# A convolution module between two projections: the weights' rounded copy made by ScalarE, and eight taps instead of six on the side path

## The edit

For all tiles of this projection but the first two, ScalarE now writes the whole `Wh` (one copy of 128x2048) instead of GpSimd. It does so for tile t+2 in its turn for tile t, ahead of that turn's other work. GpSimd waits for it and makes `Wl` alone. ScalarE makes the products of taps 0 to 7, and starts the accumulators with taps 8 and 9; VectorE is left with taps 10 to 30. The eighth product uses the buffer of the third, once GpSimd has added that. GpSimd's seven additions of a pair stand in three parts: two behind the split of the next b tile, three behind the next a tile, two behind the next z tile. GpSimd's and ScalarE's loops over this projection are unrolled. One line is not shown: the new flag `rounded_by_act` is false for every other projection.

```diff
@@ -1166,11 +1166,11 @@
     return s
 
 
-def seg_tiles(eng, seg, peel=False):
+def seg_tiles(eng, seg, peel=False, unroll=False):
 
 
     q = len(seg.phases)
-    if seg.after:
+    if seg.after or unroll:
         for j in range(seg.rounds * q):
             yield seg.base + j, (seg.base + j) // 2, (seg.base + j) % 2, j // q, j % q
         return
@@ -1192,13 +1192,13 @@
...
-                                    "taken asked made rounded")
+                                    "taken asked made rounded whole")
-    split_done, multiplied, staged, posted, taken, asked, made, rounded = weight_sems[4:]
+    split_done, multiplied, staged, posted, taken, asked, made, rounded, whole = weight_sems[4:]
@@ -1338,14 +1338,17 @@
         def seg(g):
             full, rem = divmod(g.rows, P)
             parts = [(P, slice(0, full))] + ([(rem, slice(full, full + 1))] if rem else [])
-            for t, turn, slot, i, p in seg_tiles(pool, g, peel=g.beside is not None):
+            for t, turn, slot, i, p in seg_tiles(pool, g, peel=g.beside is not None, unroll=g.rounded_by_act):
                 pool.wait_ge(landed[slot], landed_value(g, slot, i, p))
                 pool.wait_ge(multiplied, t + 1)
                 pool.sem_inc(taken, 1)
-                for rows, k in parts:
-                    pool.tensor_scalar(st.Wh[0:rows, slot, k, 0:g.width], st.raw_slot(slot)[0:rows, k, 0:g.width],
-                                       1.0, 1.0, ALU.mult, ALU.mult)
-                pool.drain()
+                if g.rounded_by_act and t - g.base >= SLOTS:
+                    pool.wait_ge(whole, t - g.base - SLOTS + 1)
+                else:
+                    for rows, k in parts:
+                        pool.tensor_scalar(st.Wh[0:rows, slot, k, 0:g.width], st.raw_slot(slot)[0:rows, k, 0:g.width],
+                                           1.0, 1.0, ALU.mult, ALU.mult)
+                    pool.drain()
                 for rows, k0, k1 in [(P, k, min(k + 2, full)) for k in range(0, full, 2)] + \
                         ([(rem, full, full + 1)] if rem else []):
                     k = slice(k0, k1)
@@ -1413,11 +1416,20 @@
             act.activation(ph.halves[0][:, ds(i * 4 + 2 * p, 2), :], st.stage[:, p, :, :],
                            ACT.Copy).then_inc(rounded, 1)
 
+        def round_weights(g, t, slot):
+            j = t - g.base + SLOTS
+            if j < g.rounds * len(g.phases):
+                act.wait_ge(landed[slot], landed_value(g, slot, *divmod(j, len(g.phases))))
+                act.wait_ge(multiplied, t + SLOTS + 1)
+                act.activation(st.Wh[:, slot, :, :], st.raw_slot(slot), ACT.Copy).then_inc(whole, 1)
+
         def seg(g):
             if not any(ph.act or ph.halves for ph in g.phases):
                 return
-            for t, turn, slot, i, p in seg_tiles(act, g):
+            for t, turn, slot, i, p in seg_tiles(act, g, unroll=g.rounded_by_act):
                 ph = g.phases[p]
+                if g.rounded_by_act:
+                    round_weights(g, t, slot)
                 if not ph.act:
                     if ph.halves:
                         round_stage(g, ph, i, p)
@@ -2796,8 +2808,8 @@
 
 
     ctx = ExitStack()
-    products, half_in, begun, gate_free, pool_done, going, summed = sems(
-        nc, ctx, "dw", "products half_in begun gate_free pool_done going summed")
+    products, half_in, begun, gate_free, third_added, pool_done, going, summed = sems(
+        nc, ctx, "dw", "products half_in begun gate_free third_added pool_done going summed")
     pad = CONV_K - 1
     U = st.spare[:, 0:3, :].rearrange("p c n -> p (c n)")[:, 0:2 * (S + 32)].rearrange("p (b n) -> p b n", b=2)
     gate = st.spare[:, 3:5, :]
@@ -2806,8 +2818,11 @@
     wts = st.spare[:, 9, 0:2 * CONV_K].rearrange("p (k b) -> p k b", b=2)
     pool_sum = st.spare[:, 10:12, :]
 
-    PROD = (pool_sum, gate, st.spare[:, 12:14, :], st.spare[:, 14:16, :], st.extra[:, :, :], st.A[:, 14:16, :])
+    THIRD = 2
+    PROD = (pool_sum, gate, st.spare[:, 12:14, :], st.spare[:, 14:16, :], st.extra[:, :, :], st.A[:, 14:16, :], halfway,
+            st.spare[:, 12:14, :])
     BESIDE = len(PROD)
+    ADDED = ((1, 2), (3, 4, 5), (6, 7))
     dw0 = st.col0["dw0"]
     weights = st.params[:, dw0:dw0 + 16 * CONV_K].rearrange("p (k c) -> p k c", c=16)
 
@@ -2835,6 +2850,8 @@
                              bias=param(st, "conv_dw_b_2", i * 4 + (2 * (p // 3) + b)) if n == 0 else 0.0,
                              scale=wts[:, k, b:b + 1]).then_inc(begun, 1)
         for k in range(BESIDE):
+            if k == BESIDE - 1:
+                e.wait_ge(third_added, i * 2 + (p // 3 + 1))
             for b in range(2):
                 ins = e.activation(PROD[k][:, b, :], U[:, b, k:k + S], ACT.Copy, scale=wts[:, k, b:b + 1])
             ins.then_inc(products, 1)
@@ -2851,20 +2868,22 @@
         first = isinstance(i, int) and i == 0 and p < 3
         if first and p == 2:
             rescale(e)
-        if first or p % 3 == 2 or isinstance(i, int) and i == 4:
+        if first or i == 4:
             return
-        add_half(e, i * 2 + (p // 3 - 1), p % 3)
-
-    def add_half(e, pair, half):
-        e.wait_ge(products, pair * BESIDE + (half + 1) * (BESIDE // 2))
-        if half == 0:
+        add_part(e, i * 2 + (p // 3 - 1), p % 3)
+
+    def add_part(e, pair, part):
+        if part == 0:
             e.sem_inc(going, 1)
-        for k in range(1, BESIDE // 2) if half == 0 else range(BESIDE // 2, BESIDE):
+        for k in ADDED[part]:
+            e.wait_ge(products, pair * BESIDE + k + 1)
             ins = e.tensor_tensor(pool_sum, pool_sum, PROD[k], ALU.add)
             if k == 1:
                 ins.then_inc(gate_free, 1)
+            if k == THIRD:
+                ins.then_inc(third_added, 1)
             e.drain()
-        if half == 1:
+        if part == 2:
             e.drain().then_inc(pool_done, 1)
 
     def conv(e, i, p):
@@ -2890,8 +2909,8 @@
                    Phase(2 * D_INNER + h * TW, act=silu)]
     seg = Seg(w, rhs, 4, phases, stride=2 * TW)
     seg.beside = add_products
-    seg.first_sums = lambda e: add_half(e, 7, 0)
-    seg.last_sums = lambda e: add_half(e, 7, 1)
+    seg.last_sums = lambda e, part: add_part(e, 7, part)
+    seg.rounded_by_act = True
     clearing = Part(ctx)
     clearing.vector(clear)
     clearing.gpsimd(lambda e: e.nop().then_inc(gate_free, 1))
@@ -3055,8 +3074,8 @@
 
     def behind_first_tile(pool, i, p):
         if (i, p) == (0, 0):
-            conv_in.first_sums(pool)
-            conv_in.last_sums(pool)
+            for third in range(3):
+                conv_in.last_sums(pool, third)
             centre_by_pivot(pool)
     part.second_half, part.beside = second_half, behind_first_tile
     return part
```

More of the change, by code:

```diff
@@ L1117, in __init__ @@
         self.made_by = self.beside = self.beside_load = self.after = self.early = self.within = None
-        self.among = False
+        self.among = self.rounded_by_act = False
         for p, ph in enumerate(phases):
```

## The computation

```python
SEQ, D_MODEL, D_INNER, CONV_WIDTH = 512, 1024, 2048, 31

def conv_module(h, w_in, dw_w, dw_b, ln_g, ln_b, w_out):
    proj = h @ w_in                          # (512, 1024) @ (1024, 6144)
    a, b, z = jnp.split(proj, 3, axis=-1)
    u = a * jax.nn.sigmoid(b)
    c = causal depthwise convolution of u over 31 tokens, one filter per channel, + dw_b
    cn = layer norm of c over the 2048 channels, * ln_g + ln_b
    y = silu(cn) * silu(z)
    return y @ w_out
```

## Baseline

| what | value |
| --- | --- |
| time before, median of 3 runs | 2674.97 us (2671.34 to 2676.17) |
| span of the profiled execution | 2673.4 us |
| PE busy over the span | 2523.2 us (94%) |
| GpSimd (POOL) busy over the span | 1561.2 us (58%) |
| VectorE (DVE) busy over the span | 1399.2 us (52%) |
| ScalarE (ACT) busy over the span | 662.8 us (25%) |
| from 842 to 879 us: PE, DVE, ACT, POOL busy | 34.30, 35.44, 14.85, 34.02 us of 37.00 |

### Profiler output for the unedited kernel

How to read it: one execution, slowest core, us unless ns; L and a number is a source line. 1 busy time by engine, 2 the same in 40 slices (tenths; PEclk the granted TensorE clock), 3 DMA queues, 4 the chain that set the end, 5 groups by cost and what they waited for, 6 DMA issues and landing times.

```text
span 2673.4 us, 32235 instructions
## 1 busy us (share of the span) xinstructions
PE 2523.2 (94%) x11690; PEld 2018.6 (76%) x11690; DVE 1399.2 (52%) x1942; ACT 662.8 (25%) x1071; POOL 1561.2 (58%) x1056
## 2 busy tenths in 40 slices
PE   6898999999999999799999998998998998999997
PEld 5785587888877775688967875866887786878875
DVE  5886652221379999868024336243356135535355
ACT  2105721100244444330022123133113211200002
POOL 2650256766689888467624746525752666666652
PEclk8998999999999999899999999999999999999998
DMA  8650022233322221122221222312331222323221
GB/s 270 221 166 1 32 64 94 94 95 95 103 71 95 80 93 63 51 95 95 79 79 47 95 80 63 95 33 63 95 95 32 79 81 77 94 94 94 95 72 43
DMA packets 231015, 231.37 MB, mean 87 GB/s; under 512 B 10011, under 2 KB 228860, under 8 KB 230780
## 3 DMA queue, kind: packets, MB, share of 16 engines
q1 hardware_dynamic: 228368, 228.87, 26.9%
q10 hardware_dynamic: 2540, 1.11, 0.2%
HBM read 227.86 MB, written 2.10 MB: 86 GB/s over the span
## 4 chain that ended last, share of the span: by engine, by line
PE 76%; DVE 13%; DVEq 5%; ACT 2%; DMA 2%; issue 2%; SPq 1%; ACTq 0%; POOLq 0%; POOL 0%
PE PS L1401 64%; DVE PS L2877 7%; DVEq L2879 2%; PE PS L1255 2%; PE PS L1974 1%; DMA raw<-in_ada_w 1%; PE PS L2176 1%; PE PS L2193 1%; PE PS L950 1%; PE PS L1965 1%; DMA raw<-in_w_in 1%; DVEq L2772 0%; DVE X L1052 0%; PE PS L2537 0%; PE PS L1618 0%
## 5 line engine op out<-in xcount | busy, mean ns | idle before, releaser
L1352 POOL TENSOR_TENSOR Wl<-raw,Wh 128x512 fp32r<-128x512 f32 (+2 forms) x768 | 1047.8, 1396 | 28.6 <-issue 0.8
L1346 POOL TENSOR_SCALAR Wh<-raw 128x2048 fp32r<-128x2048 f32 (+2 forms) x196 | 366.2, 1869 | 865.0 <-PE PS L1401 445.5
L1401 PE MATMUL PS<-Hh,Wh 128*128 128x512 f32 (+1 forms) x1976 | 785.6, 398 | 72.8 <-POOL Wl L1352 29.7
L1401 PE MATMUL PS<-Hl,Wh 128*128 128x512 f32 (+1 forms) x1976 | 778.8, 394 | 0.0
L1401 PE MATMUL PS<-Hh,Wl 128*128 128x512 f32 (+1 forms) x1976 | 778.5, 394 | 0.0
L1401 PEld LDWEIGHTS PS<-Hh,Wh 128*128 128x128 f32 (+1 forms) x1976 | 375.7, 190 | 165.2 <-issue 53.1
L1401 PEld LDWEIGHTS PS<-Hl,Wh 128*128 128x128 f32 (+1 forms) x1976 | 376.2, 190 | 80.7 <-issue 1.4
L1401 PEld LDWEIGHTS PS<-Hh,Wl 128*128 128x128 f32 (+1 forms) x1976 | 375.2, 190 | 81.3 <-issue 0.7
L1401 PE MATMUL PS<-Bh,Wh 128*128 128x512 f32 x688 | 271.8, 395 | 6.5 <-DVE Bl L3103 6.5
L1401 PE MATMUL PS<-Bl,Wh 128*128 128x512 f32 x688 | 270.1, 393 | 0.0
L1401 PE MATMUL PS<-Bh,Wl 128*128 128x512 f32 x688 | 269.8, 392 | 0.0
(11 more groups left out here) (474 smaller groups left out, 3000.2 us busy)
## 6 DMA issues: line engine op xcount, KB each, us to landing
raw<-in_w_in SPq DMA_DIRECT2D x44, 1024.0 KB, 5.7
raw<-in_w_ff SPq DMA_DIRECT2D x32, 1024.0 KB, 5.4
raw<-in_conv_w_in SPq DMA_DIRECT2D x24, 1024.0 KB, 5.2
raw<-in_ret_w_in SPq DMA_DIRECT2D x24, 1024.0 KB, 5.2
spare<-in_ada_w SPq DMA_DIRECT2D x20, 1024.0 KB, 7.8
raw<-in_w_up SPq DMA_DIRECT2D x20, 1024.0 KB, 5.3
raw<-in_w_out SPq DMA_DIRECT2D x8, 1024.0 KB, 5.0
raw<-in_conv_w_out SPq DMA_DIRECT2D x8, 1024.0 KB, 5.0
```

The costliest lines, as they stand in the source:

```text
L1346: pool.tensor_scalar(st.Wh[0:rows, slot, k, 0:g.width], st.raw_slot(slot)[0:rows, k, 0:g.width], 1.0, 1.0, ALU.mult, ALU.mult)
L1352: ins = pool.tensor_tensor(st.Wl[0:rows, slot, k, 0:g.width], st.raw_slot(slot)[0:rows, k, 0:g.width], st.Wh[0:rows, slot, k, 0:g.width].b ...
L1401: mm = pe.matmul(out, lhs, rhs, start=(k == parts[0][0] and n == 0), stop=(k == parts[-1][0] and n == 2))
```

## Expected

GpSimd's order of splits and additions was to bound the stage, with periods of 41.6 us instead of 36.9: seven add 33 us, the last pair gives back 2.8, net 30 us slower, 2705 us, range 2692 to 2716.

## Measured

Change in run time: +1.3%.

The changed kernel takes 2705.12 us (median of 4 runs, 2703.97 to 2711.76), the kernel before beside it 2673.15 us (2669.48 to 2676.17). The ratio over all runs is 1.0127 with a 95% interval of 1.011 to 1.0145 (the quotient of the two medians is 1.0120). By the medians the kernel is slower by 32 us.

What follows compares the result with a forecast made beforehand.

Steps and rivals of the forecast that it cites:

- What sets the pace: In this projection's stage, GpSimd's order becomes the bound instead of VectorE; VectorE, ready near 31.5 us, waits some 7 us.
- the last pair: Last of the eight pairs: its additions have no z tile ahead of them, so it gives back 2.8 us.
- The period: From one gate product to the next: 41.6 us instead of 36.9, seven periods adding 33 us.
- The order of events: GpSimd after a gate product: two additions, a tile's split, three additions, z tile's split, last two additions until 38.9 us.
- The first pair: First period of the stage: counted among the seven at 41.6 us instead of 36.9, with no separate term.
- The total: Whole kernel: seven periods add 33 us, the last pair gives back 2.8, net 30 us slower, 2705 us.
- The rival that the prediction named: GpSimd's last additions in time, 2.8 us back in all eight pairs, 2652 us; chance of faster by over 0.2%: 0.07.

## Looking back

### Why the prediction was right, and where two of its sizes were not

**The main cause.** The change gives GpSimd two more additions for each pair and puts them behind the split of the z tile, while VectorE needs their sum before its next gate product. (The weight tiles of the projection come in the order b, a, z for each pair of channel blocks; a period is the time from one gate product to the next.) VectorE thus waits 6.8 us in each later pair to save 2.8 us of taps, and the period grows from 36.9 to 40.7 us. With those two additions left out (two taps missing, and the sum reported ahead of the z split), the kernel took 2658.2 us, 0.52% faster than before, and the later periods fell to 34.1 us. With the two additions kept but moved ahead of the z split, the periods were 38.2 us and the kernel took 2689.8 us. With GpSimd making the rounded copy of every tile again, and only the taps changed, it took 2705.1 us, as slow as the whole change.

**What sets the pace (right).** The prediction said that GpSimd's row of splits and additions, and not VectorE, would set the period. VectorE waited for GpSimd's sum seven times, 56.7 us in all, and only the last pair, which has no z tile ahead of its last additions, was spared. That pair took 32.8 us instead of 35.7 to its final sum, which gives back the 2.8 us forecast for it.

**The period (right in kind, too long by 1 us).** The forecast was 41.6 us, measured were 40.7. The order of events was as told: first addition 6.1 us after the gate product, two additions done at 11.1 (forecast 11.4), split of the a tile from 15.3 to 20.2 (15.8 to 20.8), three additions done at 27.6 (28.5), split of the z tile done at 32.9 (33.8), last two additions done at 37.8 (38.9). The a tile's split began 0.5 us earlier than forecast, its own time was 0.1 us shorter, the three additions took 7.4 us instead of 7.7, and the last two 4.9 instead of 5.1. Six periods gave 22.6 us where the forecast had 28.

**The first pair (missed).** The prediction gave the first period the same 4.7 us as the others; it grew by 14.2 us, from 36.7 to 50.9. What was overlooked is that the third tile of the projection, the first z tile, is rounded by ScalarE too, and that ScalarE comes to it only when the norm ahead of the projection is done, at 763 us. GpSimd waited 22.4 us for it, and its 10 us of rescaling X, which it used to do in that time, moved behind the first gate product. With this one tile rounded by GpSimd again, the first period was 41.9 us and the kernel took 2698.3 us.

**The total (right, partly by offsetting terms).** The forecast of 30 us was 33 for seven periods less 2.8. The medians differ by 32.0 us and the profiled executions by 30.5 us: 1.4 until the first gate product, 14.2 in the first period, 22.6 in the six after it, less 2.9 in the last pair, 1.1 in the norm behind it, and less 6.0 over the 1,580 us that follow. No changed line runs in those 1,580 us. The clearest part of the 6.0 us is a stretch of 102 matmuls near the end, which took 29.08 us before and 26.05 us after. In the profiles of the other six kernels the same stretch took 24.8 us in four and 29.0 us in two, one of them the kernel with only the taps changed: it varies among the profiled executions and does not follow the change. The windows around it, of before and then of after (columns: us, busy time and instructions of PE, PEld, DVE, ACT and POOL, granted clock, DMA share, GB/s):

```profile
2609.00:2644.00 35.00, 34.06 (x122) 25.07 (x122) 12.76 (x19) 4.78 (x8) 12.06 (x12) 0.85 0.07 21
```

```profile
2643.00:2678.00 35.00, 34.51 (x130) 24.61 (x131) 15.19 (x22) 6.28 (x10) 12.07 (x12) 0.95 0.06 20
```

The mean granted clock was 0.85 of full speed there before and 0.95 after, in code that is the same. In both, TensorE had been idle for 2.9 us ahead of the stretch and began it at the lower of its two levels (1.2 and 2.4 GHz), with matmuls 0.43 us apart; it rose to the upper level, with matmuls 0.23 us apart, after 9.3 us before the change and after 2.9 us with it. The miss of 9.5 us in the first pair was made up by the six later periods, 5.6 us smaller than forecast in sum, and by the 6.0 us. The forecast also started from 2675 us where the median beside the changed kernel was 2673.15. That the forecast and the median agree to 0.1 us is luck.

**The rival that the prediction named (wrong, as it held).** It was that the splits run far enough ahead for GpSimd's sum to be in time, with 2652 us. The splits run no further ahead than the two weight slots allow, and the sum was late in seven pairs of eight. That the gain would have been about this large is borne out by the kernel without the two additions: 2658.2 us.

**The copy on ScalarE.** It takes 5.8 us of work from GpSimd in each pair and bought nothing: where GpSimd isn't the bound, with six products, the kernel with the copy on ScalarE took 2678.0 us, 0.23% more than before (0.09 to 0.37%); its first gate product starts 2.3 us later and its first two periods are 3.8 us longer in sum. Where GpSimd is the bound, ScalarE's copy of the a tile comes after its sixteen product halves, and GpSimd waits 4.2 us for what it would have done itself in about 2.4 with its hand-over. Only the z tile's copy saves something there: the period is 40.7 us with the copies on ScalarE and 41.4 with them on GpSimd. What the whole change would do with the a tile's copy ahead of the products wasn't tried. That wait stands in the same chain as the two additions, so an estimate from these rows is a gain of at most 4.2 us in each period, less the 1.9 us by which the copy would put off the products; no run shows it.

### What to carry to other kernels

Moving work from a full engine to one with spare time pays only if the result is back before it is wanted. Count that along the helper's own program order, from the moment its input exists to the moment the full engine needs the output. GpSimd and VectorE had 32.5 and 31.8 us of work in each pair here (145.4 and 142.2 us busy of 182, times the period of 40.7), and still made a loop of 40.7 us between them, with 3.5 and 4.2 us in it in which GpSimd waited for ScalarE. An instruction moved to another engine also moves into that engine's queue: look at what stands ahead of it there, and do so once for the steady state and once for the first turn, where the queue still holds the work of the stage before.

### What the runs showed of the hardware

GpSimd's and ScalarE's times for the same copy were equal: a 128x2048 fp32 copy with rounding took 1.92 us on GpSimd and 1.91 us on ScalarE. A two-input operation cost GpSimd more for each element: 2.41 us for the 128x1024 addition, half as many elements. The Trainium skill ("GPSIMD Engine Reference", section "3.1 Elementwise — side-by-side cycle accounting") gives about 2.6 cycles per element for a two-input operation at 1.2 GHz; an estimate from that page is 2.2 us for 1024 elements, and the measured 2.41 us agrees with it but for 0.2 us. The same section puts short loop bodies at the ports' 1.03 cycles per element; that gives an estimated 1.8 us for 2048 elements, and the measured 1.92 us of the copy is close to it.
